# Four instead of two value differences in the stick-breaking stage, and another order of its first loads

**Profiler page.** The page is one execution under the profiler, slowest core; times in us unless marked ns, Lnnn a source line. Parts: engine busy times, 40 slices in busy tenths (PEclk is TensorE's granted clock), DMA queues, the critical chain, the costliest instruction groups (busy, mean ns, idle before and its releaser), DMA issues. The chain is left out here.

```text
span 731.6 us, 11509 instructions; the slowest of 8 cores (716.3 to 731.6 us)
## 1 busy us (share of the span) xinstructions
PE 632.3 (86%) x4427; PEld 563.7 (77%) x4427; DVE 401.4 (55%) x670; ACT 344.1 (47%) x657; POOL 127.7 (17%) x70
## 2 busy tenths in 40 slices
PE   2768999998759999999999992799987989999695
PEld 1768999997757889997788881678775879887584
DVE  4552353447725644999999901576556445443343
ACT  4442654557635643144443002465665856556141
POOL 1353343400001220103023211102031321000000
PEclk9989998999977999999999996799999999999798
DMA  9889676534130462213234487999500200000351
GB/s 216 225 219 250 205 217 189 158 101 158 45 109 29 108 157 95 77 70 122 82 94 116 131 187 183 231 237 283 141 16 0 87 30 2 1 2 1 103 215 57
DMA packets 92596, 90.49 MB, mean 124 GB/s; under 512 B 8735, under 2 KB 81871, under 8 KB 91134
## 3 DMA queue, kind: packets, MB, share of 16 engines
q1 hardware_dynamic: 92542, 89.75, 44.3%
HBM read 66.18 MB, written 22.50 MB: 121 GB/s over the span
## 5 line engine op out<-in xcount | busy, mean ns | idle before, releaser
L464 PE MATMUL p_ps<-h_hi 128*128 128x256 f32 (+1 forms) x240 | 72.6, 303 | 15.5 <-DVE p_stage L668 10.7
L1506 DVE TENSOR_TENSOR_SCAN c_rem<-c_rem,c_hidden 128x2064 f32<-128x2064 f32 (+1 forms) x16 | 54.0, 3390 | 42.6 <-ACT c_rem L1462 33.0
L464 PE MATMUL p_ps<-h_lo,h_hi 128*128 128x256 f32 (+1 forms) x240 | 70.6, 294 | 0.0
L464 PE MATMUL p_ps<-h_hi,h_lo 128*128 128x256 f32 (+1 forms) x240 | 70.0, 292 | 0.0
L464 PEld LDWEIGHTS p_ps<-h_hi 128*128 128x128 f32 x240 | 48.0, 200 | 17.2 <-issue 13.6
L1017 PE MATMUL b_ps<-h_hi,b_w_hi 128*128 128x416 f32 (+1 forms) x160 | 56.5, 353 | 0.4 <-DVE b_stage L1170 0.4
L1128 DVE TENSOR_SCALAR_CACHE_REDUCE plain_ki<-b_score,b_mids 128x2064 f16<-128x2064 f32 x24 | 56.5, 2355 | 0.0
L1017 PE MATMUL b_ps<-h_hi,b_w_lo 128*128 128x416 f32 (+1 forms) x160 | 56.3, 352 | 0.0
L1017 PE MATMUL b_ps<-h_lo,b_w_hi 128*128 128x416 f32 (+1 forms) x160 | 56.3, 352 | 0.0
L1017 PE MATMUL b_ps<-b_w_hi,h_hi 128*128 128x512 f32 (+1 forms) x136 | 53.9, 396 | 1.3 <-DVE b_stage L1170 1.3
L1017 PE MATMUL b_ps<-b_w_hi,h_lo 128*128 128x512 f32 (+1 forms) x136 | 53.5, 394 | 0.0
(11 more groups left out here) (247 smaller groups left out, 1530.5 us busy)
## 6 DMA issues: line engine op xcount, KB each, us to landing
p_xt<-in_x SPq DMA_DIRECT2D x16, 512.0 KB, 5.7
plain_h_hi<-in_w_own SPq DMA_DIRECT2D x15, 512.0 KB, 6.3
plain_h_lo<-in_w_own SPq DMA_DIRECT2D x15, 512.0 KB, 6.1
h_hi<-s_k_c SPq DMA_DIRECT2D x14, 516.0 KB, 19.1
s_k_c<-b_stage SPq DMA_DIRECT2D x32, 208.0 KB, 2.2
key_raw<-in_w_key SPq DMA_DIRECT2D x8, 512.0 KB, 4.0
s_v_c<-plain_h_lo SPq DMA_DIRECT2D x16, 256.0 KB, 3.0
plain_h_lo<-in_w_out SPq DMA_DIRECT2D x8, 512.0 KB, 10.9
```

The lines of the kernel that those rows point to most:

```text
L464: ins = nc.tensor.matmul(out, w, h, start=k == 0 and j == 0, stop=k == KT - 1 and j == 2)
L1506: nc.vector.tensor_tensor_scan(r[:, ::-1], r[:, ::-1], hidden[:, NKEY - n:][:, ::-1], 1.0, ALU.mult, ALU.max).then_inc(scanned, 1)
```

**Starting point.**

- time, median of 3: 734.84 us (734.39 to 773.49)
- the profiled execution: 733.33 us, its span 731.6 us on the slowest core
- spans of the eight cores: 716.3 to 731.6 us
- TensorE matmul busy: 632.3 us, 86%
- VectorE busy: 401.4 us, 55%
- ScalarE busy: 344.1 us, 47%
- GpSimd busy: 127.7 us, 17%
- moved by DMA: 90.49 MB, 124 GB/s on average

**Computes.**

```python
def stick_breaking_mixer(q, k, v, pos):
    def block(args):
        qb, qpos = args
        z = jnp.einsum('bqhd,bshd->bhqs', qb, k).astype(jnp.float32) * D_HEAD ** -0.5
        causal = (pos[None, :] < qpos[:, None])[None, None]
        sp = jnp.where(causal, jax.nn.softplus(z), 0.0)
        tail = lax.cumsum(sp, axis=3, reverse=True)
        a = jnp.exp(jnp.where(causal, z - tail, -jnp.inf))
        return jnp.einsum('bhqs,bshd->bqhd', a.astype(v.dtype), v)
```

**Modification.** Four value tiles instead of two have their difference made in the third stage. As there are two places to read them back into, the sync queue waits, for the third and the fourth, until the difference that last used the place is done. The keys of head 1 are loaded ahead of the mask of hidden keys and of group 0's queries, instead of behind both.

```diff
-DIFFERENCES = TILES - 2
+DIFFERENCES = TILES - 4
...
         @block.sync
         def _(sp):
+            load_stick_keys(sp, scr, 1, kc[1], kc_in[1])
+            sp.dma_start(hidden[:, NKEY - HALF:], t["stick_hidden"]).then_inc(hidden_in, 16)
             load_queries(sp, scr["q_c"][0], qc[0], qc_in)
-            sp.dma_start(hidden[:, NKEY - HALF:], t["stick_hidden"]).then_inc(hidden_in, 16)
-            load_stick_keys(sp, scr, 1, kc[1], kc_in[1])
 
             sp.wait_ge(last_values, 16 * (TILES - DIFFERENCES))
             for k in range(DIFFERENCES, TILES):
+                if k >= DIFFERENCES + 2:
+                    sp.wait_ge(v_done, k - 1 - DIFFERENCES)
                 load_previous_values(sp, scr, prod[:, k % 2, :], k, previous_in[k % 2])
             for g in range(GROUPS):
                 last = group_keys(g) - 1
...
             for k in range(DIFFERENCES, TILES):
-                pool.wait_ge(previous_in[k % 2], 16)
+                pool.wait_ge(previous_in[k % 2], 16 * ((k - DIFFERENCES) // 2 + 1))
                 v = value_place(plain, key_raw, k)
                 nc.gpsimd.tensor_tensor(v, prod[:, k % 2, :].rearrange("p (k n) -> p k n", k=4), v, ALU.subtract).then_inc(v_done, 1)
```

**Estimate beforehand.** The prediction saw TensorE waiting at the seam and for the second head's keys. Seam 4.4 us plus order 5.6 made 10, minus 2 for new waits left 8 us gained: 727 us, range 721 to 733.

**After the run.** Run time went up by 0.8%.

The changed kernel takes 739.01 us (median of 15 runs, 736.44 to 743.62) beside 733.39 us of the kernel before: a ratio of 1.008, 95% interval 1.0058 to 1.0102. It is slower by 0.8%, clear of the noise, and not 1% faster as forecast. The spans of its cores are 723.7 to 737.4 us; the profiled span is 737.4 us.

A forecast was written before the change was run, and what follows sets the result against it.

The forecast's parts named there:

- The shorter seam between second and third stage: Between second and third stage: two differences move behind the seam, second stage ends at 441.1 us, 4.4 us gained.
- Second head's keys first: Head of third stage: keys loaded before mask and queries land near 448.6 us; the order gives 5.6 us.
- The new wait of about 2 us: Third stage, right behind the second head: queries, now loaded last, land at 454.5 us, so TensorE waits about 2 us.
- The hold of the sync queue: Third stage: sync queue waits for two differences, third head's keys issued near 459 us instead of 451.81; costs 1.5 to 2.
- An early start should carry through: Third stage, 480 to 520 us: TensorE busy 8.90 to 9.79 us in every 10, so an early start should last.
- Four differences done in time: Third stage: the four differences done near 462.5 us, ahead of the products that read them, at some 462 to 464.
- The strongest way to be slower: Third stage: sync queue stalls longer on the differences, later keys come 12 us or more too late, time 738 us.

**Why the prediction was wrong.**

The forecast was 727 us, 1% faster, range 721 to 733; measured was 739.01 us, ratio 1.008. The main cause is the sync queue's wait for the first two differences, which the change brings with it: all later loads stand behind that wait, and it cost some 8 us of the third stage.

**The shorter seam between second and third stage (forecast 4.4 us): right in kind.** From the last value copy to the next stage the median core went from 4.8 to 1.8 us, 3.0 us won. The forecast read it from the slowest core, which had the longest seam of the eight, 5.8 us, and left 1.4 us between copy and stage where it took 1.8.

**Second head's keys first (forecast 5.6 us): right when alone.** The keys came 8.5 us into the stage instead of 14.5, and with the order of the loads alone changed TensorE ran 5.6 us ahead of the kernel before from the fifth to the fifteenth of the stage's sixteen steps. The new wait of about 2 us that the forecast took off was there, but not for the queries: TensorE waited 1.92 us for the first scan, and that had waited for the mask, which landed 10.3 us into the stage and not 8.9.

**The hold of the sync queue (forecast 1.5 to 2 us back): this step failed, and it is the main cause of the slower kernel.** The third and the fourth read of value rows wait for the first two differences, and all later loads stand behind them. The forecast saw this, but had the third head's keys issued near 459 us in a stage that starts at 441.1, 18 us in; they were issued 24.8 us in. It took each difference at its 1.3 us of before, though it itself moved the scans forward. With the keys first, the second scan starts at 453.23, right before the rows land, where before the two differences fell between two scans. Beside the scan the first difference took 4.61 us and the second 3.26. With the old order of the loads and four differences, the first two were clear of the scans, and the keys were indeed issued 18.4 us in (median). In the changed kernel TensorE waited 8.19 us for them, and some 2 us more went in the lower clock behind that wait. So instead of leading by 5.6 us it ran 3.7 us late up to the fifteenth step.

The hold cost a second time, in a way that the forecast did not have at all. While the queue stood, DMA stood: 3 GB/s in five microseconds in which it otherwise moves some 240. The loads behind it came later by that, also the 1 MB of gates that ScalarE needs in the fifteenth step: it was issued 89.3 us into the stage instead of 80.1. ScalarE waited 4.0 us for it (median), and with the lower clock behind that wait the stage lost 5.8 us more.

Two runs show the hold as the cause. Putting it alone on a kernel with the new order and only two differences made the third stage 7.9 us longer, the load of the gates 8.5 us later and the ratio 1.0105 instead of 0.9995. Taking it out of the changed kernel, by four places for the rows read back instead of two, with the four differences and the order left as they are, brought 1.008 to 0.9992.

**"An early start should carry through": this failed too, apart from the hold.** TensorE was busy 8.90 to 9.79 us in every 10, and from that the forecast concluded that it sets the pace to the end of the stage. But the gates landed only 3.5 us before their use, behind 19 small loads and a DMA that is busy all the time, and TensorE's lead did not bring them forward: with the order alone changed they were issued 80.1 us into the stage, as before. There 5.6 us of lead ended in 4.8 us of wait for the gates, the clock fell, and the time stayed (0.9995). So even without the hold the forecast gain would not have come. With four places and the gates loaded earlier, seam and order gave 0.9884, some 8.5 us of 733.13: about the 8 us that the forecast had for the change itself.

**Four differences done in time: right, but by luck.** They were done 28.5 us into the stage where the forecast had 21.4. The first products that read them would have started some 27 us in, as they did where nothing was held; TensorE was by then waiting for the third head's keys and came to them 36.7 us in. (The products that the forecast went by, at 472.5 us before, read the first eight tiles; those that read the last four tiles start at 478.70.)

**The strongest way to be slower**, the queue stalled longer on the differences and a time of 738 us, is what happened, with keys 8 us too late instead of 12 and the gates making up the rest; but the range ended at 733.

On the slowest core the stage is 12.2 us longer than before, and the terms add up to that: second head's keys 5.5 us sooner, the wait for the third head's keys 8.2, some 1 us net in the steps around it, the gates' wait 6.3, and 2.2 in the slow steps behind it. What stays open is how the hold divides: where the first two differences were clear of the scans the third head's keys were issued 18.4 us in instead of 23.2 (medians), but no run moves the scans alone. And that the new order makes the hold worse rests, in the times, on two intervals that just touch.

**What to carry to other kernels.**

A wait in a queue that issues loads in order is paid by every load behind it, also by one 60 us later where DMA has no spare time between: give the reads that need it a place of their own, or put them behind the loads that the critical engine needs next. Before counting an early start as a gain, look for the next load that lands just ahead of its use; here one with 3.5 us of slack took a lead of 5.6 us away whole. And where an operation is moved beside another engine's work, take its time from a row in which both run, not from one in which it ran alone.

**What the runs showed of the hardware.**

In the kernel before and the changed one, a GpSimd subtraction of two SBUF operands, 128x512, takes 1.26 to 1.29 us alone and 4.61 us when it starts 0.9 us into a VectorE scan of 128x2064; a scan of 128x1040 behind it took 3.33 instead of 2.33 us. Both fit an instruction that waits for the other engine's to end. From 465 to 470 us, while it waited for keys, TensorE did nothing, and from 470 to 475 it was granted a clock of 0.50, the lower of its two levels (1.2 GHz): four score products took 1.49 us there and 0.90 us at a clock of 1.00. Behind the 6.7 us of waiting for the gates 32 products took 3.28 us instead of 1.97.
